# The experts' first block loaded and gathered inside the routing stage, and gate and up weights side by side

## The edit

Three views are laid over `weight_room`, which now lives until the experts stage ends: block 0's gate and up weights, its down weights, and both buffers of gathered rows. Their semaphores are made ahead of both stages. In `route`, SyncE issues the loads of block 0 after the store of accumulator tile 5, once the plan is written; GpSimd clears the row buffers and gathers blocks 0 and 1 once the slot tokens are written. In the input, gate and up weights of an expert stand side by side, so one transfer of 2 MB replaces two of 1 MB, and one product of 512 columns replaces two of 256.

```diff
@@ alloc_room
+    k.first_gate_up = room[:, 0:4 * D].rearrange("p (c n) -> p c n", c=DC)
+    k.first_down = room[:, 4 * D:6 * D].rearrange("p (f n) -> p f n", f=2)
+    k.first_x = [room[:, (6 + u) * D:(7 + u) * D] for u in range(2)]
@@ alloc_routing
+    k.gu_loaded, k.down_loaded, k.x_gathered = ([ctx.enter_context(nc.semaphore(f"{n}{u}")) for u in range(2)]
+                                                for n in ("gu_loaded", "down_loaded", "x_gathered"))
@@ route, sync
             for t, R in enumerate(rows_of):
                 sp.wait_ge(acc_ready, t + 1)
                 sp.dma_start(d["acc"][t * P:t * P + R], acc[t % 2][0:R]).then_inc(acc_stored[t % 2], 16)
+                if t == 5:
+                    sp.wait_ge(proj_done, NT + 1)
+                    sp.wait_ge(plan_ready, 1)
+                    first = bass.ds(sp.value_load(k.plan[0:1, 0:1], min_val=0, max_val=NE - 1) * P, P)
+                    sp.dma_start(k.first_gate_up.rearrange("p c f -> p (c f)"), d["exp_gate_up"][first]).then_inc(k.gu_loaded[0], 16)
+                    sp.dma_start(k.first_down.rearrange("p c f -> p (c f)"), d["exp_down"][first]).then_inc(k.down_loaded[0], 16)
@@ route, gpsimd
+            g.wait_ge(proj_done, NT + 1)
+            for u in range(2):
+                g.memset(k.first_x[u], 0.0)
+            g.drain()
+            g.wait_ge(toks_ready, 1)
+            g.wait_ge(x1_stored, 16 * (NT + 1))
+            for u in range(2):
+                g.indirect_dma_start(k.first_x[u], None, d["x1"], bass.IndirectOffsetOnAxis(k.toks[:, u:u + 1], 0),
+                                     bounds_check=NTOK - 1, oob_is_err=False).then_inc(k.x_gathered[u], 16)
@@ route, vector
             nc.vector.tensor_copy(k.plan[:, P - 3:P - 1], ws[0:1, 0:2])
+            v.drain().then_inc(plan_ready, 1)
...
             nc.vector.tensor_tensor(k.toks[:, 0:NBLK], vacant[:], pG[:, 0:NBLK], ALU.add)
+            v.drain().then_inc(toks_ready, 1)
             for t in range(6, NT + 1):
                 add_shared(t)
@@ experts
-        wg, wu, wd = two(sb, "e_gate", [P, DC, FE]), two(sb, "e_up", [P, DC, FE]), two(sb, "e_down", [P, 2, D])
-        xg, xT = two(sb, "e_x", [P, D]), two(sb, "e_xT", [P, DC, P])
+        wgu, wd = [k.first_gate_up, sb("e_gate_up1", [P, DC, 2 * FE])], [k.first_down, sb("e_down1", [P, 2, D])]
+        xg, xT = k.first_x, two(sb, "e_xT", [P, DC, P])
@@ experts, sync
-                sp.dma_start(wg[u][:].rearrange("p c f -> p (c f)"), d["exp_gate"][rows]).then_inc(gu_loaded[u], 16)
-                sp.dma_start(wu[u][:].rearrange("p c f -> p (c f)"), d["exp_up"][rows]).then_inc(gu_loaded[u], 16)
+                sp.dma_start(wgu[u][:].rearrange("p c f -> p (c f)"), d["exp_gate_up"][rows]).then_inc(gu_loaded[u], 16)
...
-            load_gate_up(0, 0)
-            load_down(0, 0)
             load_gate_up(1, 1)
@@ experts, gpsimd
-            for u in range(2):
-                g.memset(xg[u][:], 0.0)
-            g.drain()
-            gather(k.toks[:, 0:1], 0)
-            gather(k.toks[:, 1:2], 1)
             g.wait_ge(x_turned, 3)
@@ experts, tensor
-                pe.wait_ge(gu_loaded[u], i * 32 + 32)
-                for w, at in ((wg, 0), (wu, FE)):
-                    for c in range(DC):
-                        mm = nc.tensor.matmul(pG[u][:, at:at + FE], xT[u][:, c], w[u][:, c], start=(c == 0), stop=(c == DC - 1))
+                pe.wait_ge(gu_loaded[u], i * 16 + 16)
+                for c in range(DC):
+                    mm = nc.tensor.matmul(pG[u][:], xT[u][:, c], wgu[u][:, c], start=(c == 0), stop=(c == DC - 1))
```

More of the change, by code:

```diff
@@ L1888, in route @@
         dv, pp, choices_ready, placed = (sem(n) for n in ("d_steps", "p_steps", "choice_onehots", "placed"))
+        plan_ready, toks_ready = sem("plan_ready"), sem("toks_ready")
         scores_ready, x1_stored, sums_read = sem("scores_ready"), sem("x1_stored"), sem("mask_sums_read")
@@ L2357, in experts @@
         pG, pY = two(ps, "e_pG", [P, 512]), two(ps, "e_pY", [P, 2, 512])
-        gu_loaded, down_loaded, gathered = two(sem, "gu_loaded"), two(sem, "down_loaded"), two(sem, "x_gathered")
+        gu_loaded, down_loaded, gathered = k.gu_loaded, k.down_loaded, k.x_gathered
         y_added, ysb_free = sem("y_added"), sem("ysb_free")
@@ L2729, in more_inputs @@
         "sh_gate": a["sh_w_gate"][0], "sh_up": a["sh_w_up"][0], "sh_down": a["sh_w_down"][0],
-        "exp_gate": a["exp_w_gate"][0].reshape(NE * P, DC * FE), "exp_up": a["exp_w_up"][0].reshape(NE * P, DC * FE),
+        "exp_gate_up": np.concatenate([a["exp_w_gate"][0].reshape(NE * P, DC, FE), a["exp_w_up"][0].reshape(NE * P, DC, FE)],
+                                      2).reshape(NE * P, DC * 2 * FE),
         "exp_down": a["exp_w_down"][0].reshape(NE * P, 2 * D), "ln2_g": a["ln2_g"], "ln2_b": a["ln2_b"],
@@ L2823, in build @@
                     step(nc, k, d)
-            for step in steps[5:6]:
+            for step in steps[5:7]:
                 step(nc, k, d)
-        for step in steps[6:]:
+        for step in steps[7:]:
             step(nc, k, d)
```

## The program it belongs to

```python
def swiglu(x, wg, wu, wd):
    return jnp.dot(jax.nn.silu(jnp.dot(x, wg)) * jnp.dot(x, wu), wd)

def moe_ffn(h, router_w, router_bias, w_gate, w_up, w_down, sh_gate, sh_up, sh_down):
    ...
    # each of 1032 tokens chooses 6 of 64 experts; slots are sorted by expert, in blocks of 128
    block_e = ...   # expert of each block
    slot_tok, slot_w = ...   # token and weight of each slot
    def expert_block(i, acc):
        tok = slot_tok[i]
        e = block_e[i]
        y = swiglu(h_pad[tok], w_gate[e], w_up[e], w_down[e])
        return acc.at[tok].add(y.astype(jnp.float32) * slot_w[i][:, None])
    acc = lax.fori_loop(0, n_blocks, expert_block, jnp.zeros((n + 1, d), jnp.float32))
    return (acc[:n] + swiglu(h, sh_gate, sh_up, sh_down).astype(jnp.float32)).astype(h.dtype)
```

## Where the time went without the edit

| what | value |
|---|---|
| median of 3 runs | 2484.72 us |
| profiled execution, its own time | 2485.38 us |
| its span | 2483.7 us |
| TensorE busy | 2240.5 us, 90% |
| gate products (256 columns), busy, x1072 | 244.8 us |
| up products (256 columns), busy, x1072 | 242.3 us |
| down products (512 columns), busy, x536 | 241.2 us |
| landing of a 1 MB load of gate, up, down, median | 6.8, 8.8, 8.2 us |
| DMA engines' busy share during the experts | 9 tenths or more in each slice |

### Its profile

The page is one execution under the profiler, slowest core; times in us unless marked ns, Lnnn a source line. Parts: engine busy times, 40 slices in busy tenths (PEclk is TensorE's granted clock), DMA queues, the critical chain, the costliest instruction groups (busy, mean ns, idle before and its releaser), DMA issues. The chain is left out here.

```text
span 2483.7 us, 37660 instructions
## 1 busy us (share of the span) xinstructions
PE 2240.5 (90%) x11523; PEld 1643.2 (66%) x11523; DVE 797.3 (32%) x2239; ACT 461.8 (19%) x1053; POOL 398.9 (16%) x631
## 2 busy tenths in 40 slices
PE   7999998949999599999887998969999999999990
PEld 4676755829999566777653543547777777777760
DVE  3434332640000244445423667611111111111115
ACT  1111112410000045544220110001111111111111
POOL 0000000222222043222100010012222222222212
PEclk9999996957999679999897999989999999999995
DMA  6111102257986610000404210069999999999984
GB/s 243 49 34 49 34 25 106 70 136 232 290 289 211 145 46 6 10 6 5 168 40 142 90 53 18 26 237 347 355 351 361 348 360 357 348 358 349 360 258 162
DMA packets 183740, 439.11 MB, mean 177 GB/s; under 512 B 49836, under 2 KB 119412, under 8 KB 157208
## 3 DMA queue, kind: packets, MB, share of 16 engines
q1 hardware_dynamic: 125616, 326.95, 35.5%
q0 software_dynamic: 26016, 85.16, 13.4%
q10 hardware_dynamic: 32000, 25.70, 3.3%
HBM read 383.02 MB, written 69.78 MB: 182 GB/s over the span
## 5 line engine op out<-in xcount | busy, mean ns | idle before, releaser
L949 PE MATMUL ph<-pages,weight_room 128*128 128x128 f32 (+1 forms) x2176 | 260.0, 284 | 21.9 <-DMA pages<-o_kv_cmp_prompt 21.9
L949 PEld LDWEIGHTS ph<-pages,weight_room 128*128 128x128 f32 x2176 | 258.4, 201 | 23.0 <-issue 22.6
L2480 PE MATMUL e_pG<-e_gate,e_xT 128*128 128x256 f32 x1072 | 244.8, 382 | 1.1 <-ACT e_xT L2520 1.1
L2480 PE MATMUL e_pG<-e_up,e_xT 128*128 128x256 f32 x1072 | 242.3, 379 | 0.0
L2494 PE MATMUL e_pY<-e_down,e_hT 128*128 128x512 f32 x536 | 241.2, 593 | 0.5 <-ACT e_hT L2537 0.5
L2480 PEld LDWEIGHTS e_pG<-e_up,e_xT 128*128 128x128 f32 x1072 | 203.7, 190 | 27.7
L2480 PEld LDWEIGHTS e_pG<-e_gate,e_xT 128*128 128x128 f32 x1072 | 200.5, 192 | 26.5 <-ACT e_xT L2520 1.6
L2434 POOL DMA_INDIRECT s_acc<-e_y,add_rows x67 | 106.4, 1587 | 572.4 <-ACT e_y L2554 566.7
L2566 DVE TENSOR_TENSOR e_h<-e_silu,e_pG 128x256 f32<-128x256 f32 x67 | 28.2, 421 | 436.2 <-ACT e_silu L2533 436.2
L2494 PEld LDWEIGHTS e_pY<-e_down,e_hT 128*128 128x128 f32 x536 | 96.8, 190 | 96.9 <-issue 96.8
L1192 PE MATMUL att_pO<-v_rows,probsT 128*128 128x128 f32 x1056 | 143.9, 281 | 0.0
(11 more groups left out here) (499 smaller groups left out, 2777.5 us busy)
## 6 DMA issues: line engine op xcount, KB each, us to landing
e_gate<-i_exp_gate SPq DMA_DIRECT2D x67, 1024.0 KB, 6.8
e_up<-i_exp_up SPq DMA_DIRECT2D x67, 1024.0 KB, 8.8
e_down<-i_exp_down SPq DMA_DIRECT2D x67, 1024.0 KB, 8.2
pages<-i_cache_kv_cmp ACTq DMA_DIRECT2D x192, 128.0 KB, 6.3
pages<-i_cache_kv_cmp SPq DMA_DIRECT2D x192, 128.0 KB, 5.9
pages<-i_cache_kv_cmp POOLq DMA_DIRECT2D x128, 128.0 KB, 5.4
w_in_sb<-i_w_in SPq DMA_DIRECT2D x3, 2048.0 KB, 12.2
weight_room<-i_x SPq DMA_DIRECT2D x8, 512.0 KB
```

Of the source, the lines that this page charges most:

```text
L949: mm = nc.tensor.matmul(ph[h][:, kv * P:kv * P + n], w1[:, kv, c], moving(c, kv), start=(c == 0), stop=(c == EC - 1))
L2480: mm = nc.tensor.matmul(pG[u][:, at:at + FE], xT[u][:, c], w[u][:, c], start=(c == 0), stop=(c == DC - 1))
```

## Forecast, written ahead of the run

Two limits follow each other: TensorE's idle until token rows are gathered, then TensorE's own products in the experts. Sum: 2484.7 - 11.3 (earlier start) - 2.7 (wide products) = 2470.7 us; predicted 2471 us, between 2467 and 2476.

## Timing with the edit

About level: a run takes 0.35% less time than it did.

The changed kernel takes 2476.33 us, the median of 7 runs (2473.26 to 2478.39); the kernel before, in the same series, 2484.41 us (2481.39 to 2486.23, 7 runs). The ratio is 0.9965, with a 95% interval of 0.9955 to 0.9975: 8.1 us less by the medians. The median lies 0.3 us beyond the upper end of the range that was given, 2467 to 2476, and the gain is 59% of the forecast 13.7 us. Runs of one kernel spread over 5 us, so the traces, which show single terms to a tenth of a microsecond, carry what follows.

The account below looks back on a forecast made before the run.

Parts of the forecast that it names:

- The idle of TensorE between the stages is the place: Between routing and experts: TensorE idles 16.37 us for gathered rows; early loads and gathers let block 0 start about 1633.5, 11.3 us gained.
- They share the engines with the last stores of the accumulator, which I expect to lose little: End of routing: 3 MB of weights and two gathers from about 1617 run beside the last stores, with little loss expected.
- milder miss: End of routing: stores held up behind the early loads would take back 2 to 5 us only.
- The clock stays low after the shorter idle: First transposes of the experts: 1.97 us against 1.04 to 1.05 later; clock expected to stay low, so nothing more comes back.
- Wide products: Steady state of the experts: gate and up take 7.03 us instead of 7.07, 0.04 us for each of 67 blocks, 2.7 us.
- One load of 2 MB arrives in time: Experts stage: the bytes are the same, and one 2 MB transfer has nearly a block and a half to land.
- The way to end slower: Experts: DMA engines busy throughout; a late 2 MB load costing 0.3 us in 67 blocks, 20 us, gives 2490 us; slower 0.03.

## Afterwards

### Why the prediction was right in direction and too large by the held stores

**The idle of TensorE between the stages is the place: right.** The prediction put the gain where TensorE stands still between the routing stage and the experts stage. Before the change it stood 16.37 us idle until the first gathered rows landed, and it waited for almost nothing afterwards. With the loads and gathers inside the routing stage, block 0's gate and up products end 7.1 us sooner, counted from the same point of the routing stage (36.46 us after the addition of the shared expert's tile 5 instead of 43.54). That is the main cause of the measured 8.1 us, and most of it is the gathers': with them early and the loads left in the experts stage it was 6.3 us.

**"They share the engines with the last stores of the accumulator, which I expect to lose little": this step failed.** The prediction put the loss to the held stores at nothing, TensorE's first transposes at 1633.5 and the gain at 11.3 us. They came at 1637.09, and the gain, from 1644.81, is 7.7 us; counted from tile 5's addition it is 7.2 us, so the term was 4.1 us too large. That is most of the 5.6 us by which the measured gain falls short of the forecast (8.1 against 13.7), and it hangs on one delayed row, the last addition of the shared expert (8 rows, tile 8). The loads of 3 MB went out at 1616.67, and the DMA engines, busy 0.30 of the stretch from 1620 to 1626 before, were busy 0.99 of it with 412 GB/s. The store of tile 6, issued at 1619.12, took 13.0 us instead of 2.6, and the last addition, which writes the same buffer, started 4.2 us later against tile 5's addition. The store has 6.3 us of slack there (issued 8.9 us before the addition would start, 2.6 us under way when alone), which hid that much of the 10.4 us of delay and not the rest. The prediction named this as a "milder miss" of 2 to 5 us and left it out of the sum. Rows of the kernel before allowed an estimate: 3 MB of loads, 1 MB of gathers and the store itself are 4.7 million bytes, and at the 424 GB/s that the engines moved between 1640 and 1650 they take 11.1 us from 1616.7. The store would land at about 1628 instead of 1622, with nearly all its slack spent. The other 4 us up to 1632.12 came on top: the engines moved 213 GB/s from 1617 to 1620 and 297 GB/s from 1626 to 1633, and tile 7's store ran beside. Why they moved less then is not shown.

**Runs that show it.** With the loads issued at 1549, when the DMA engines are nearly idle (busy 0.09 of the stretch from 1540 to 1560 in the changed kernel), and the plan copied out early enough for that, the first transposes came 20.15 us after tile 5's addition instead of 24.35, and the kernel took 2470.67 us, the time that was forecast for the change itself. The terms of the forecast hold there too: the transposes came 11.4 us sooner than before the change (forecast 11.3), the later blocks took 2.65 us less (forecast 2.7). With the loads in ScalarE's queue instead of SyncE's the last addition came 3.2 us sooner, 1.0 us late still: the queue's order is the smaller part of the store's delay (3.2 us of 10.4). The larger part stays while loads and gathers run beside it in other queues; the gathers by themselves made the store take 4.2 to 7.1 us, never past its slack. With the last tile in a buffer of its own the addition was on time, and yet the first transposes came only 1.7 us sooner, because the end of the stage waits for the stores too (they start 1.84 to 1.87 us after the last store has landed, in both kernels). With the loads behind the last store the addition was on time too, and TensorE paid by waiting 3.44 us for its weights.

**What the early loads were worth as they stand: nearly nothing.** With block 0's loads put back to the start of the experts stage and the gathers left early the kernel took 2476.01 us, as the changed one did, and block 0's gate and up products ended 6.3 us sooner than before the change; the early loads added 0.7 us. Issued at 1549, out of the way of the stores, they add 4.6 us (these products end 32.64 us after tile 5's addition instead of 37.20).

**The clock stays low after the shorter idle: right.** The prediction expected TensorE to start at a low clock as before and nothing to come back. In the changed kernel the granted clock is 0.50 from 1633 to 1640 and 0.77 on average from 1640 to 1650; the first sixteen products of 512 columns take 9.31 us until the next group starts, against 6.87 us in the steady state. Before the change the same work took 9.17 us, with a granted clock of 0.50 from 1640 to 1650. The idle became 7 us shorter (16.37 to 9.16 us) and gave nothing back.

**Wide products: right, with a slightly smaller size.** One product of 512 columns in place of two of 256 was to save 0.04 us in each of 67 blocks, 2.7 us. From the end of block 0's gate and up products to the last down products it was 757.26 us before and 755.27 us after, 2.0 us less; with the wide products alone it was 754.63, 2.6 us less. The 0.6 us between 755.27 and 754.63 are spread evenly, a step of 11.42 us from block to block against 11.41; their cause was not found. The Trainium skill, on the page "TensorE: Matmul & The Clock Gate", section "Wait — 56ns, not 53.3ns?", gives each matmul at 2.4 GHz a fixed cost of about 2.5 ns beside the time of its columns. The profile counts sixteen matmuls fewer in a block, which by that fixed cost save an estimated 0.04 us. The trace agrees: from block to block it is 11.45 us before and 11.42 or 11.41 us with the wide products.

**One load of 2 MB arrives in time: right.** The way to end slower was a late 2 MB load, 0.3 us in each of 67 blocks or 20 us in all, for 2490 us (added to 2470.7 it is nearer 2491). The load takes 9.1 us (median), and TensorE waits for no weights in the whole stage.

**The sum.** From the traces: 7.1 us at the start, 2.0 us in the blocks, 0.3 us from the last down products to the end, and 0.5 us by which this execution reached tile 5 sooner: 9.9 us between the two spans. The last is scatter between executions that arises ahead of the changed code, and the medians of 7 runs have 8.1 us. So the traced terms come to 9.4 us; the 1.3 us between that and the medians lie within the 5 us over which the runs of one kernel spread.

### What to carry to other kernels

Work that is moved into an idle stretch has to be laid over the transfers that are already there, not only over the engines: ask which wait comes after each transfer that shares the stretch, how much slack it has, and how many bytes now run ahead of it. A large load is better issued when its inputs exist and the DMA engines are idle, which can be long before the stage that wants it: here 67 us sooner was worth another 4 us. And when a prefetch gains less than it should, first move one of its transfers alone, as that tells which of them pays.

### What the runs showed of the hardware

A store of 512 KB that takes 2.6 us alone took 13.0 us behind 3 MB of loads in the same queue, and 9.8 us beside them in another queue, with two gathers in a third in both cases. With the two gathers beside it and no loads it took 4.2, 4.3 and 7.1 us. Another queue was thus a weak protection here: it gave back 3.2 us of 10.4.

What follows a stage starts at a fixed distance from its last store: in five of the kernels whose rows were gathered early TensorE's first transposes came 1.84 to 1.87 us after that store had landed, and 2.7 us where SyncE had the two loads to issue in between.

TensorE started at the lower of its two clock levels, 1.2 GHz, after an idle of 16.37 us (before the change) and after one of 4.96 us (loads at 1549): the first transposes took 1.97 and 1.96 us against 1.05 us in the steady state, and block 0's gate and up products 9.17 and 9.69 us against 6.87 us. The granted clock of the second, from 1635 to 1641, is the third figure from the end:

```profile
1635.00:1641.00 6.00, 5.42 (x7) 2.36 (x8) 0.47 (x1) 0.37 (x1) 0.99 (x1) 0.50 0.72 301
```

Over all eight kernels these products took 8.49 to 9.73 us, in no order of the idle before them: 8.49 us after 7.47 us of idle, 9.31 us after 9.16 us.
